# A one-core decoder layer: modulation weights split into a part ahead of the chunks and a part during them

## The chip, the cores and the metric

The kernel runs on one core of one Trainium2 chip. The metric is the device time in microseconds (us) of one execution, as the median of repeated runs. All data is float32; large products are made from split operands (a high and a low part in the 32-bit form that TensorE reads at once), small ones in plain float32.

## The reference, cut to what matters

The input is a prompt of 2048 tokens and a sample batch of 8 sequences of 8 tokens, width 1024, one layer. A conditioning vector per sequence (9 rows in all) is turned into six rows of modulation, which shift, scale and gate the two sub-layers:

```python
mod = c @ w_ada + b_ada                       # w_ada: 1024 x 6144
sh1, sc1, g1, sh2, sc2, g2 = jnp.split(mod, 6, axis=-1)
u = x * (1.0 + sc1[:, None]) + sh1[:, None]
proj = u @ w_in                               # w_in: 1024 x 1536, columns p | xr | gr
y_pool, new_pool = _pool_mixer(p, pool_buf, n_prev, w_pool, pool_scale)
xc, new_conv = _causal_conv(xr, conv_buf, w_conv, b_conv)
h_seq, h_last = _rg_lru(xc, h0, w_a, b_a, w_x, b_x, lam)
mix = jnp.concatenate([y_pool, h_seq * jax.nn.gelu(gr)], axis=-1) @ w_out
x = _layer_norm(ALPHA * x + (1.0 + g1[:, None]) * mix, ln1_g, ln1_b)
u2 = x * (1.0 + sc2[:, None]) + sh2[:, None]
x = _layer_norm(ALPHA * x + (1.0 + g2[:, None]) * _hier_moe(u2, ...), ln2_g, ln2_b)
```

Only `sh1` and `sc1` (2048 of the 6144 columns of `w_ada`) are needed before the input projection. The other four rows are first used after the output projection.

## The kernel before, in words

Five engines run five instruction lists that meet at semaphores. SP issues all direct loads and stores, in program order: while SP waits for one thing, nothing behind that wait is issued. The stages are:

1. **Modulation.** `w_ada` comes in as 12 groups of 512 columns (2 MB each) in three buffers (L328, L346), `w_in` in four loads of 1.5 MB between them (L340, L343). PE multiplies the 9 rows of `c` by each group (`ada`, L1511), DVE adds the bias (L1004) and then adds 1 to scales and gates (L1007, L1008). PE turns `sh1` and `sc1` so that a channel lies on a partition.
2. **Sample.** PE projects the 64 sample tokens, and one more row that carries `sh1`, straight from the unsplit `w_in` (L1602), turns the result, and runs the sample's gates (L1558) and pooling products (L1565). In the meantime ACT, DVE and POOL split `w_in` into a high part (L708) and low parts (L1034, L589).
3. **Chunks.** The prompt goes through `mixers` in 8 chunks of 256 tokens. In a chunk PE makes 12 projections of 8 x 3 products each (L1537 to L1539); I call their places orders 0 to 11. Orders 0 to 3 give `xr`, 4 to 7 give `p`, 8 to 11 give `gr`. Gate products stand before orders 8 and 9, pooling products after orders 9, 10 and 11, and the next chunk's `x` is turned at the end (L1484). ACT evacuates every projection (L729, L736) in order; PE may be two orders ahead of it. DVE runs the recurrence of chunk i mostly during chunk i + 1: three groups of `lru_coefficients` and scan (L1072, L1117), then the convolution of chunk i + 1 (L1058), then the fourth group (its last instruction is L1118). POOL multiplies h by the gate (L603), whose semaphore is `ylru_ready`.
4. **SP in the chunks.** One trip of SP's loop is `load_x(i + 1)` (L371), `store_y(i)` (wait L375, stores L377: it needs all four `ylru_ready` of chunk i) and two stores of zeros (L386).
5. **Behind the chunks.** In the last chunk ACT splits `w_out` (`out_hi`, L760: the first four pieces wait until four loads of `w_out` are in), POOL and DVE make its low parts (L618, L1112). Then come the output projection with layer norm and router, the experts and the last layer norm. This part is not touched.

The places that the steps below touch are SP's list, `ada` and `mixers` of PE, and ACT's `chunk(i, last=True)`:

Of the kernel before, what the change touches and what calls it, by code (L numbers as in the profile page):

```python
# [5 lines left out]
P = 128  # L6
D = 1024
KD = D // P
# [3 lines left out]
C = 256  # L12
# [22 lines left out]

SLOTS = (2 * NTOK + NE * P - 1) // P
# [53 lines left out]
def build(nc, A):  # L90
    with ExitStack() as ctx:
# [70 lines left out]
        w_ada = [place(ada_arena, 10240 + n * 4096, KD, 512) for n in range(3)]  # L162
        mod = place(ada_arena, 22528, 6 * D)
# [38 lines left out]
        def scratch(n):  # L202
# [30 lines left out]
        cT = sb("cT", [P, KD, NM])  # L233
# [37 lines left out]
            consts c_in vec_in ba_in gates_in gates_zero wpool_in st_in x_loaded xs_loaded w_in_in ada0 ada1 ada2  # L271
            cT_mm cT_ok ada_mm ada_ok mod_ok modT_mm modT_ok vec_mm vec_ok st_mm xsT_mm mod_stored dve_order act_order
# [14 lines left out]
        ada_d = A["w_ada"][0].rearrange("(k p) (g n) -> g p k n", p=P, n=512)  # L287
# [13 lines left out]
        def in_cols(k):  # L301

            return w_in[:, k, :].rearrange("p (q n) -> p q n", n=DH)

        def gate_bank(j, q):

            return 4 + q if j % 2 == 0 else q
# [15 lines left out]
        def _(sp):  # L323

            sp.dma_start(c_rows[0:1, :], A["c_prompt"]).then_inc(S["c_in"], 16)
            sp.dma_start(c_rows[1:NM, :], A["c_sample"]).then_inc(S["c_in"], 16)
            for n in range(3):
                sp.dma_start(w_ada[n], ada_d[n]).then_inc(S[f"ada{n}"], 16)  # L328
            sp.dma_start(mod[0:NM, :], all_parts(A["b_ada"][0], NM)).then_inc(S["ba_in"], 16)
# [7 lines left out]


            w_in_d = A["w_in"][0].rearrange("(k p) n -> p k n", p=P)
            sp.dma_start(w_in[:, 0:2, :], w_in_d[:, 0:2, :]).then_inc(S["w_in_in"], 16)  # L340
            with sp.Fori(1, 4) as j:
                sp.wait_ge(S["w_in_in"], 16 * j)
                sp.dma_start(w_in[:, ds(2 * j, 2), :], w_in_d[:, ds(2 * j, 2), :]).then_inc(S["w_in_in"], 16)  # L343
                for n in range(3):
                    sp.wait_ge(S["ada_mm"], 3 * j + n - 2)
                    sp.dma_start(w_ada[n], ada_d[ds(3 * j + n, 1)].rearrange("a p k n -> p (a k) n")).then_inc(S[f"ada{n}"], 16)  # L346
            sp.dma_start(xin, xp_d[0]).then_inc(S["x_loaded"], 16)
            sp.wait_ge(S["gates_zero"], 1)
            for w, name in ((wa, "w_a"), (wx, "w_x")):
                heads = A[name][0].rearrange("(j q) i o -> q i j o", q=2)  # L350
                for q in range(2):
                    sp.dma_start(w[64 * q:64 * q + 64, :, 64 * q:64 * q + 64], heads[q]).then_inc(S["gates_in"], 16)
            sp.dma_start(wp, A["w_pool"][0].rearrange("g i o -> i g o")).then_inc(S["wpool_in"], 16)

            sp.dma_start(A["out_5"][0][:, 0:PB - DEC_T, :], A["state_pool"][0][:, DEC_T:PB, :]).then_inc(S["out_stored"], 16)
            sp.wait_ge(S["mod_ok"], 1)
            sp.dma_start(mod_d[:, 2 * D:6 * D], mod[0:NM, 2 * D:6 * D]).then_inc(S["mod_stored"], 16)
# [23 lines left out]
            sp.wait_ge(S["pool_evac"], NG)  # L381
            sp.wait_ge(S["ylru_ready"], NG)
            sp.dma_start(yT_d[NT - 1][:, :, 0:NS], yT[:, :, 0:NS]).then_inc(S["y_stored"], 16)
# [4 lines left out]
            with sp.Fori(1, NCH - 1) as i:  # L388
                load_x(i + 1)
                store_y(i)  # L390
                zero_tiles(i)
# [23 lines left out]
            def load_rows():  # L415
# [4 lines left out]
                sp.wait_ge(S["mod_stored"], 16)  # L420
# [140 lines left out]
        def _(pool):  # L561
# [9 lines left out]
            o.did(pool.iota(part_i[:], pattern=[[0, 1]], base=0, channel_multiplier=1, allow_small_or_imprecise_dtypes=True))  # L571
            o.did(pool.memset(wa, 0.0))
# [13 lines left out]
            for k in range(KD // 2):  # L586
                pool.wait_ge(S["win_hi"], k + 1)
                pool.wait_ge(S["ada_mm"], 12)
                pool.tensor_tensor(w_in_lo[:, :, k, :], in_cols(k), w_in_hi[:, :, k, :].bitcast(F32),  # L589
                                   ALU.subtract).then_inc(S["win_lo_pool"], 1)  # L590
# [17 lines left out]
            with pool.Fori(1, NCH) as i:  # L608
                o.enter(i, 1, NG)
                gate_input(i, C)  # L610

                pool.wait_ge(S["y_stored"], 16 * TPC * i - 16 * TPC + 16)
                gate_output(i, C, *by_group)
# [82 lines left out]
        def _(act):  # L696
# [7 lines left out]
            for k in range(KD):  # L704
                act.wait_ge(S["w_in_in"], 16 * (k // 2 + 1))
                if k == KD // 2:
                    act.wait_ge(S["ada_mm"], 10)
                act.activation(w_in_hi[:, :, k, :], in_cols(k), ACT.Copy).then_inc(S["win_hi"], 1)  # L708

            def uT_evac(i):  # L710

                for k in range(KD):
# [84 lines left out]
            for n in range(3):  # L797
                act.wait_ge(S["rows_mm"], n + 1)
                act.activation(rows_s[0:NS + 1, n, :], bank[2 + n][0:NS + 1, :], ACT.Copy).then_inc(S["rows_ok"], 1)
            for n, dst in enumerate((xr_s[:, :, :, CB:CB + DEC_T], p_s[:, :, :, PB:PB + DEC_T], None)):  # L800
# [12 lines left out]
            uT_evac(1)  # L813
# [154 lines left out]
        def _(dve):  # L968
            o = Order(dve, S["dve_order"])

            dve.wait_ge(S["cT_mm"], 1)
            dve.tensor_copy(cT[:], bank[6][:, 0:KD * NM].rearrange("p (k r) -> p k r", r=NM)).then_inc(S["cT_ok"], 1)
# [26 lines left out]
            dve.wait_ge(S["ba_in"], 16)  # L999
            with dve.Fori(0, 4) as j:  # L1000
                for n in range(3):
                    dve.wait_ge(S["ada_mm"], 3 * j + n + 1)
                    cols = mod[0:NM, ds(1536 * j + 512 * n, 512)]
                    dve.tensor_tensor(cols, bank[n][0:NM, :], cols, ALU.add).then_inc(S["ada_ok"], 1)  # L1004
            dve.wait_ge(S["ada_ok"], 12)

            o.step(dve.tensor_scalar(mod[0:NM, SC1:SH2], mod[0:NM, SC1:SH2], 1.0, None, ALU.add))  # L1007
            dve.tensor_scalar(mod[0:NM, SC2:6 * D], mod[0:NM, SC2:6 * D], 1.0, None, ALU.add).then_inc(S["mod_ok"], 1)  # L1008
            dve.wait_ge(S["modT_mm"], 1)
            dve.tensor_copy(modT[:], bank[6][:, 0:2 * KD * NM].rearrange("p (k r) -> p k r", r=NM)).then_inc(S["modT_ok"], 1)  # L1010
# [7 lines left out]
            o.did(dve.memset(eps[:], LN_EPS))  # L1018

# [5 lines left out]
            o.step(dve.tensor_tensor(u_s, bank[7][:, :].rearrange("p (k s t) -> p k s t", k=KD, s=DEC_B),  # L1025
# [3 lines left out]
            dve.wait_ge(S["ada_mm"], 12)  # L1029
            for k in range(KD // 2, KD):  # L1030
                dve.wait_ge(S["win_hi"], k + 1)
                if k == 6:
                    dve.wait_ge(S["mod_stored"], 16)
                dve.tensor_tensor(w_in_lo[:, :, k, :], in_cols(k), w_in_hi[:, :, k, :].bitcast(F32),  # L1034
                                  ALU.subtract).then_inc(S["win_lo_dve"], 1)

            dve.wait_ge(S["win_lo_pool"], KD // 2)
            dve.wait_ge(S["win_lo_dve"], KD // 2)
# [5 lines left out]

            def u_low(i):

                for k in range(KD):
                    dve.wait_ge(S["uT_hi_ok"], KD * (i - 1) + k + 1)
                    dve.scalar_tensor_tensor(uT_lo[:, k, :], bank[turn_bank(k)][:, 0:C], modT[:, KD + k, 0:1],  # L1049
                                             uT_hi[:, k, :].bitcast(F32), ALU.mult, ALU.subtract).then_inc(S["uT_lo_ok"], 1)  # L1050
# [97 lines left out]
            u_low(1)  # L1148
# [16 lines left out]
            o.leave(NCH - 1)  # L1165
            chunk(NCH, last=True)
# [314 lines left out]
        def _(pe):  # L1481
# [19 lines left out]
            def ada(j, first=False):  # L1501

                for n in range(3):
                    if first and n == 2:
                        turn_vectors()
                    pe.wait_ge(S[f"ada{n}"], 16 * (j + 1))
                    if not first:

                        pe.wait_ge(S["ada_ok"], 3 * j + n - 2)
                    for k in range(KD):  # L1510
                        last = pe.matmul(bank[n][0:NM, :], cT[:, k, :], w_ada[n][:, k, :], start=k == 0, stop=k == KD - 1)  # L1511
                    last.then_inc(S["ada_mm"], 1)

            ada(0, first=True)
            with pe.Fori(1, 4) as j:
                ada(j)
            pe.wait_ge(S["mod_ok"], 1)
            for k in range(2 * KD):
# [329 lines left out]
```

## Time and profile before

| what | us |
|---|---|
| median of 3 runs (1369.53 to 1372.69) | 1369.7 |
| the profiled execution, its own time | 1373.82 |
| its span, from the first to the last instruction | 1372.0 |
| start of the first product of chunk 1, in the span | 163.5 |
| one chunk | 43.7 |

Positions are microseconds from the start of the span. PE is TensorE, PEld its weight loads, DVE VectorE, ACT ScalarE, POOL GpSimd, SPq the queue of SyncE. "Granted clock" is the share of TensorE's full clock (1.00 is 2.4 GHz, 0.50 is 1.2 GHz). The wait that ends last in a stretch is what sets its length; the busy time of an engine does not tell that by itself. A plain float32 product shows as two MATMUL instructions.

### The profile page before, as it was taken

The numbers are of one execution on the slowest core, as the hardware profiler recorded it, in microseconds if no ns is written. First come the engines' busy times: TensorE is split into PE (matmuls) and PEld (weight loads), VectorE is DVE, ScalarE is ACT, GpSimd is POOL, SyncE is SP. The second block draws the span as 40 slices with busy tenths as digits, with TensorE's granted clock in tenths as the row PEclk, the third lists the DMA queues.
The fourth block names the chain that finished last, engine by engine and source line by source line (L and its number), as shares of the span: only waits on it lengthen the run. The fifth ranks groups of instructions, "written<-read, shape, count | busy, mean of one in ns | idle before, by whom it ended". The sixth has DMA issues, their size and how long they took to land.

```text
span 1372.0 us, 23166 instructions
## 1 busy us (share of the span) xinstructions
PE 1246.8 (91%) x6695; PEld 979.1 (71%) x6696; DVE 932.1 (68%) x1827; ACT 503.2 (37%) x936; POOL 358.5 (26%) x439
## 2 busy tenths in 40 slices
PE   7796899999999898999999729999999999999596
PEld 1122599999999797788877528888888888888342
DVE  1005559888989898889899986555666556523188
ACT  1010444355344543111111123454555455422175
POOL 0004022122212253121121023443445445532100
PEclk9897899999999999999999859999999999999798
DMA  8992010222202535434334367878998898874673
GB/s 264 388 340 73 1 39 23 69 92 92 81 11 92 187 110 175 153 123 164 143 123 131 114 223 238 226 196 214 275 269 231 243 266 245 243 181 87 186 289 146
DMA packets 119241, 231.36 MB, mean 169 GB/s; under 512 B 11413, under 2 KB 70041, under 8 KB 119157
## 3 DMA queue, kind: packets, MB, share of 16 engines
q1 hardware_dynamic: 105375, 180.50, 38.2%
q0 software_dynamic: 13824, 50.34, 16.0%
q8 instruction: 22, 0.36, 0.1%
q14 instruction: 20, 0.16, 0.0%
HBM read 161.49 MB, written 69.97 MB: 169 GB/s over the span
## 4 chain that ended last, share of the span: by engine, by line
PE 63%; DVE 22%; issue 5%; ACT 4%; DMA 3%; SPq 1%; POOL 1%; DVEq 1%; ACTq 0%; POOLq 0%
PE bank L1537 16%; PE bank L1539 16%; PE bank L1538 16%; PE bank L1484 5%; PE bank L1511 5%; DVE arena L1184 2%; PE bank L1602 2%; DVE arena L1072 2%; DVE ada_arena L1465 1%; DVE arena L1058 1%; DMA arena<-in_w_in 1%; PE bank L1558 1%; PE bank L1673 1%; DVE st L1187 1%; DVE arena L1200 1%
## 5 line engine op out<-in xcount | busy, mean ns | idle before, releaser
L1537 PE MATMUL bank<-parts 128*128 128x256 f32 (+2 forms) x1472 | 512.2, 348 | 19.3 <-DVE parts L1381 10.6
L1539 PE MATMUL bank<-parts 128*128 128x256 f32 (+2 forms) x1472 | 497.2, 338 | 0.0
L1538 PE MATMUL bank<-parts 128*128 128x256 f32 (+2 forms) x1472 | 496.8, 337 | 0.0
L1537 PEld LDWEIGHTS bank<-parts 128*128 128x128 f32 x1472 | 283.1, 192 | 52.4 <-issue 14.9
L1539 PEld LDWEIGHTS bank<-parts 128*128 128x128 f32 x1472 | 282.7, 192 | 28.9
L1538 PEld LDWEIGHTS bank<-parts 128*128 128x128 f32 x1472 | 283.4, 193 | 26.0
L1484 PE MATMUL bank<-ident,arena 128*128 128x128 f32 (+4 forms) x788 | 116.7, 280 | 12.9 <-DMA arena<-u_d,tok_i 6.1
L1484 PEld LDWEIGHTS bank<-ident,arena 128*128 128x128 f32 (+4 forms) x788 | 94.0, 146 | 39.4 <-DVE parts L1049 7.8
L1374 DVE TENSOR_TENSOR parts<-arena,parts x90 | 104.9, 1221 | 15.0 <-ACT parts L886 14.3
L1386 DVE TENSOR_TENSOR arena<-arena,bank 128x256 f32<-128x256 f32 x48 | 20.2, 420 | 133.5 <-ACT arena L896 125.8
L1511 PE MATMUL bank<-ada_arena,cT 128*9 128x512 f32 x192 | 87.0, 616 | 16.4 <-DMA ada_arena<-in_w_ada 16.4
L603 POOL TENSOR_TENSOR arena<-arena 128x256 f32<-128x256 f32 (+1 forms) x36 | 26.1, 728 | 270.0 <-DVE h_last L1118 247.3
L886 ACT ACTIVATE parts<-arena x90 | 88.7, 1057 | 0.2 <-issue 0.2
L662 POOL DMA_INDIRECT y_d<-arena,tok_out x48 | 84.3, 1756 | 16.5 <-issue 16.5
L896 ACT ACTIVATE arena<-bank 128x256 f32<-128x256 f32 x48 | 18.4, 384 | 178.0 <-PE bank L1539 173.4
L729 ACT ACTIVATE arena<-bank,proj_b 128x256 f32<-128x256 f32 x64 | 30.4, 475 | 139.2 <-PE bank L1539 139.2
L1511 PEld LDWEIGHTS bank<-ada_arena,cT 128*9 128x9 f32 x192 | 17.7, 93 | 84.0 <-issue 84.0
L1397 DVE TENSOR_SCALAR arena<-bank,wslot 128x512 f32<-128x512 f32 x48 | 36.0, 749 | 49.1 <-PE bank L1539 46.3
L1381 DVE TENSOR_TENSOR parts<-bank,parts 128x512 fp32r<-128x512 f32 x96 | 61.8, 685 | 9.5 <-ACT parts L891 6.9
L659 POOL COPY tok_out<-tok_i 128x1 int32 (+1 forms) x48 | 15.6, 324 | 194.5 <-DMA y_d<-arena,tok_out 152.5
L906 ACT ACTIVATE arena<-bank,wslot 128x512 f32<-128x512 f32 x48 | 33.0, 689 | 79.7 <-PE bank L1539 75.2
L1537 PE MATMUL bank<-parts,y_arena 128*128 128x512 f32 (+1 forms) x144 | 59.5, 413 | 2.1 <-POOL y_arena L624 2.1
(254 smaller groups left out, 1864.8 us busy)
## 6 DMA issues: line engine op xcount, KB each, us to landing
ada_arena<-in_w_ada SPq DMA_DIRECT2D x12, 2048.0 KB, 11.0
arena<-in_w_gate SPq DMA_DIRECT2D x16, 1024.0 KB
arena<-in_w_up SPq DMA_DIRECT2D x16, 1024.0 KB
arena<-in_w_down SPq DMA_DIRECT2D x16, 1024.0 KB
y_d<-zero SPq DMA_DIRECT2D x17, 512.0 KB, 6.2
arena<-in_x_prompt SPq DMA_DIRECT2D x8, 1024.0 KB, 7.1
yT_d<-arena SPq DMA_DIRECT2D x16, 512.0 KB, 4.6
arena<-yT_d SPq DMA_DIRECT2D x16, 512.0 KB, 5.7
```

The lines of the kernel that those rows point to most:

```text
L662: pool.indirect_dma_start(out=y_d, out_offset=bass.IndirectOffsetOnAxis(ap=tok_out[b][:, 0:1], axis=0), in_=y_sb[b], in_offset=None, compu ...
L729: act.activation(dst, bank[2 + m % 2][:, 0:C], ACT.Identity, bias=proj_b[:, m:m + 1]).then_inc(S["proj_evac"], 1)
L886: act.activation(part(w_hi, e & 1, n), raw_part(e & 1, n), ACT.Copy).then_inc(S["w_hi"], 1)
L906: act.activation(y_sb[b][:, 0:512], bank[5][:, :], ACT.Copy, scale=wslot[:, ds(s, 1)]).then_inc(S["y_act"], 1)
L1374: dve.tensor_tensor(part(w_lo, e & 1, n), raw_part(e & 1, n), part(w_hi, e & 1, n).bitcast(F32), ALU.subtract).then_inc(S["w_lo"], 1)
L1381: dve.tensor_tensor(xT_lo[:, k, :], bank[h][:, :].rearrange("p (k n) -> p k n", n=P), xT_hi[:, k, :].bitcast(F32), ALU.subtract).then_inc( ...
L1397: dve.tensor_scalar(y_sb[b][:, 512:1024], bank[6][:, :], wslot[:, ds(s, 1)], None, ALU.mult).then_inc(S["y_dve"], 1)
L1484: return pe.transpose(out, in_, ident[0:rows, 0:rows])
L1511: last = pe.matmul(bank[n][0:NM, :], cT[:, k, :], w_ada[n][:, k, :], start=k == 0, stop=k == KD - 1)
L1537: pe.matmul(out, x_hi, w_hi, start=start, stop=False)
L1538: pe.matmul(out, x_hi, w_lo, start=False, stop=False)
L1539: return pe.matmul(out, x_lo, w_hi, start=False, stop=stop)
```

## The change

`w_ada` is now read in three groups of 2048 columns. Group 0 (`sh1`, `sc1`) comes in ahead of the chunks in four loads of two k each. A product of 32 columns of `cT` (9 used) by 512 columns writes to partitions 32j to 32j + 31 of one bank, for j = 0 to 3, so that a group of 2048 columns fills one bank. Groups 1 and 2 come in one k at a time (1 MB, one buffer `w_ada`), and are multiplied in `late_ada`, between orders of chunks 1 to 7: four steps in chunk 1, after orders 5, 7, 9 and 11, and two steps in each of chunks 2 to 7, after orders 1 and 8. They accumulate in banks 4 and 5, so the gate products use banks 0, 1, 6, 7. `w_in` comes in six pieces of 1 MB, in the order in which the sample's projections use them, and is split by these pieces. The first chunk's `x` is turned around the sample's projections, and the sample's gates and pooling products stand inside chunk 1, before order 2 (`sample`). In the last chunk, after DVE's sums for the two late groups (`late_ok`), eight small stores write them out, and one piece of `w_out` (k = 6), whose place they held, is loaded behind these stores.

```diff
+            for n in range(4):
+                sp.dma_start(w_ada0[:, 2 * n:2 * n + 2, :], ada_d[0][:, 2 * n:2 * n + 2, :]).then_inc(S[f"ada{n}"], 16)
...
+            sp.wait_ge(S["cT_mm"], 1)
             sp.dma_start(xin, xp_d[0]).then_inc(S["x_loaded"], 16)
+            for n, (q, h) in enumerate(IN_ORDER):
+                if n == 2:
+                    load_mixer_weights()
+                sp.dma_start(in_half(q, h), w_in_d[:, 4 * h:4 * h + 4, q, :]).then_inc(S[f"w_in{n}"], 16)
...
+            load_x(2)
+            sp.wait_ge(S["p_free"], NG)
+            sp.wait_ge(S["xr_free"], NG)
+            load_ada(1, 0)
+            for n in range(2):
+                load_bias(mod_late[n], n + 1, "bl_in")
+            for n, (g, k) in enumerate(((2, 0), (1, 1), (2, 1), (1, 2))):
+                sp.wait_ge(S["ada_mm"], n + 2)
+                load_ada(g, k)
...
+            store_y(1)
+            zero_tiles(1)
+            with sp.Fori(2, NCH - 1) as i:
                 load_x(i + 1)
+                sp.wait_ge(S["ada_mm"], 2 * i + 2)
+                load_ada(2, i)
+                sp.wait_ge(S["ada_mm"], 2 * i + 3)
+                load_ada(1, i + 1)
                 store_y(i)
                 zero_tiles(i)
...
             load_x(NCH)
-            for k in (4, 5, 6):
+            sp.wait_ge(S["ada_mm"], 2 * NCH)
+            load_ada(2, KD - 1)
+            zero_tiles(NCH - 1)
+            sp.wait_ge(S["ada_mm"], 2 * NCH + 1)
+            for k in (4, 5):
                 load_out(k, "w_out_in")
-            zero_tiles(NCH - 1)
             sp.wait_ge(S["y_stored"], 16 * TPC * (NCH - 2) + 16)
+            sp.wait_ge(S["late_ok"], 1)
+            for n in range(2):
+                for j in range(4):
+                    sp.dma_start(mod_rows[n + 1, j], mod_late[n][CW * j:CW * j + NM, :]).then_inc(S["mod_stored"], 16)
             sp.wait_ge(S["out_evac"], 3)
             load_out(7, "w_out_in")
+            sp.wait_ge(S["mod_stored"], 16 * 8)
+            load_out(6, "w_out_in")
...
+            dve.wait_ge(S["bl_in"], 128)
+            dve.wait_ge(S["ada_mm"], 2 * NCH + 1)
+            for n in range(2):
+                o.did(mod_sum(mod_late[n], bank[4 + n][:, :], n + 1))
+            o.wait()
+            dve.memset(spare[0:1, 0:1], 0.0).then_inc(S["late_ok"], 1)
             chunk(NCH, last=True)
...
+            def ada(k, g, w, start, stop):
+                row = c_now[:] if k is None else cT[:, k, :]
+                for j in range(4):
+                    last = pe.matmul(bank[(2, 4, 5)[g]][CW * j:CW * j + CW, :], row, w[:, DH * j:DH * j + DH], start=start, stop=stop)
+                return last
...
+            def late_ada(i, order):
+                if isinstance(i, int) and i == 1:
+                    steps = {5: (0, 1, 1), 7: (0, 2, 2), 9: (1, 1, 3), 11: (1, 2, 4)}
+                else:
+                    k = KD - 1 if isinstance(i, int) else None
+                    steps = {1: (k, 1, 2 * i + 1), 8: (k, 2, 2 * i + 2)}
+                if order in steps:
+                    k, g, n = steps[order]
+                    pe.wait_ge(S["ada_in"], 16 * n)
...
+                    ada(k, g, w_ada, k == 0, k == KD - 1).then_inc(S["ada_mm"], 1)
...
-            pe.wait_ge(S["proj_evac"], 3 * NG)
-            gates(0, range(NG), NS, first=True)
-            for g in range(NG):
-                pool_group(0, g, NS, first=True)
-            pe.wait_ge(S["gates_evac"], 2 * NG)
-            turn_chunk(1, first=True)
...
+            mixers(1, lambda: turn_chunk(2), sample=sample_mixers)
+            with pe.Fori(2, NCH - 1) as i:
                 mixers(i, lambda: turn_chunk(i + 1))
+            mixers(NCH - 1, lambda: turn_chunk(NCH))
```

The order of the instructions shows it at two places. The first is SP's loop over the chunks, before (names in brackets are the semaphores waited for):

```order
L371 ISA [waits xT_ready]
L371 DMA arena<-in_x_prompt 128x2x1024
L374 ISA
L377 ISA [waits ylru_ready,pool_evac]
L377 DMA yT_d<-arena 1024x1x128
L377 ISA
```

and now, where L388 is the load of x, L400 a load of one k of a late group, L394 the store of a chunk's output and L404 a store of zeros:

```order
L388 ISA [waits xT_ready]
L388 DMA arena<-in_x_prompt 128x2x1024
L423 ISA
L400 ISA [waits ada_mm]
L400 DMA arena<-in_w_ada 128x2048
L425 REGISTER_ALU
L400 ISA [waits ada_mm]
L400 DMA arena<-in_w_ada 128x2048
L391 ISA
L394 ISA [waits ylru_ready,pool_evac]
L394 DMA yT_d<-arena 1024x1x128
```

Both late loads of a trip stand between its load of x and its wait for `ylru_ready`; behind that wait are, as before, the stores, and then the next trip's load of x and late loads.

The second is PE's list behind order 8 of a chunk in its loop. Before (L1539 is the last product of the order, L1557 the wait for the convolution, L1558 the gate products for groups 2 and 3):

```order
L1539 MATMUL bank<-parts 128x256
L1553 REGISTER_ALU
L1557 REGISTER_ALU [waits xc_ready]
L1558 MATMUL bank<-arena 128x256 [waits gates_evac]
L1557 REGISTER_ALU
```

and now (L1604 is the last product of the order, L1576 the late products, L1623 the gate products):

```order
L1604 MATMUL bank<-parts 128x256
L1647 ISA
L1576 MATMUL bank<-arena,c_now 32x512 [waits c_now,ada_in]
L1576 MATMUL bank<-arena,c_now 32x512 x3
L1618 REGISTER_ALU
L1622 REGISTER_ALU [waits xc_ready]
L1623 MATMUL bank<-arena 128x256 [waits gates_evac]
```

Four float32 products have come in between, and the first of them waits for its load. The gate products and orders 9 to 11 stand behind it.

## Rows read from the trace of the kernel before

**Rows 1.** The page: busy time of each engine.

```profile
PE 1246.8 (91%) x6695; PEld 979.1 (71%) x6696; DVE 932.1 (68%) x1827; ACT 503.2 (37%) x936; POOL 358.5 (26%) x439
```

**Rows 2.** The chain of waits up to chunk 1: start, us, what.

```profile
44.27 64.00 PE bank L1511 x144
...
125.44 23.21 PE bank L1602 x48
```

**Rows 3.** The timeline of PE up to chunk 1.

```profile
9.94 16.01 PE L1511 MATMUL bank<-ada_arena,cT 128*9 128x512 f32 x32 [5.36 <-DMA ada_arena<-in_w_ada]
...
152.07 1.24 PE L1558 MATMUL bank<-arena 128*128 128x64 f32 x8 [2.29 <-ACT arena L809]
...
160.06 3.69 PE L1484 MATMUL bank<-ident,arena 128*128 128x128 f32 x16
163.48 0.58 PE L1537 MATMUL bank<-parts 128*128 128x256 f32 x1
```

**Rows 4.** The timeline of SP's queue at the start: start, us, line, operation.

```profile
1.56 4.75 SPq L328 DMA_DIRECT2D ada_arena<-in_w_ada  x3
...
11.51 0.26 SPq L331 DMA_DIRECT2D arena<-in_b_conv  x1
...
14.42 0.60 SPq L336 DMA_DIRECT2D arena<-in_x_sample  x1
```

**Rows 5.** Stretches: PE, PEld, DVE, ACT, POOL busy, granted clock, DMA share, GB/s.

```profile
40.00:42.00 2.00, 0.00 (x0) 0.00 (x0) 0.00 (x0) 1.59 (x2) 0.00 (x0) 0.50 1.05 388
...
47.00:48.00 1.00, 1.00 (x2) 0.14 (x1) 0.00 (x0) 0.00 (x0) 0.00 (x0) 0.50 1.05 389
48.00:49.00 1.00, 1.00 (x3) 0.18 (x2) 0.00 (x0) 0.00 (x0) 0.00 (x0) 0.81 1.03 383
```

**Rows 6.** The timeline of DVE while the modulation is made.

```profile
53.49 0.68 DVE L1004 TENSOR_TENSOR ada_arena<-bank,ada_arena 9x512 f32 x1 [18.08 <-PE bank L1511]
```

**Rows 7.** The timeline of ACT at the start of chunk 1.

```profile
164.28 1.28 ACT L787 ACT_TABLE_LOAD   x1
```

**Rows 8.** The timeline of SP's queue in chunk 1.

```profile
179.00 0.44 SPq L371 DMA_DIRECT2D arena<-in_x_prompt  x1
```

**Rows 9.** A stretch in chunk 1, columns as in rows 5.

```profile
183.00:184.00 1.00, 1.00 (x10) 1.00 (x10) 0.93 (x3) 0.00 (x0) 0.00 (x0) 1.00 0.51 205
```

**Rows 10.** The timeline of PE in chunk 2, up to the start of chunk 3.

```profile
207.50 0.38 PE L1537 MATMUL bank<-parts 128*128 128x256 f32 x1 [0.16 <-issue]
...
235.22 1.02 PE L1558 MATMUL bank<-arena 128*128 128x256 f32 x4
...
251.16 0.38 PE L1537 MATMUL bank<-parts 128*128 128x256 f32 x1
```

**Rows 11.** The timeline of POOL in chunk 2.

```profile
235.06 0.73 POOL L603 TENSOR_TENSOR arena<-arena 128x256 f32<-128x256 f32 x1 [12.11 <-DVE h_last L1118]
```

**Rows 12.** The timeline of SP's queue in chunk 2.

```profile
236.03 1.39 SPq L377 DMA_DIRECT2D yT_d<-arena  x2
237.63 2.62 SPq L386 DMA_DIRECT2D y_d<-zero  x2
240.80 0.91 SPq L371 DMA_DIRECT2D arena<-in_x_prompt  x1
```

**Rows 13.** A stretch in chunk 2, columns as in rows 5.

```profile
247.00:248.00 1.00, 1.00 (x6) 0.47 (x5) 0.94 (x7) 0.94 (x3) 0.00 (x0) 1.00 0.17 66
```

**Rows 14.** What SP's queue waited for: us in total, times, longest.

```profile
SPq L375 <- POOL arena L603: 251.2, 7, 56.3
```

**Rows 15.** The timeline of ACT in chunk 8.

```profile
493.75 1.05 ACT L760 ACTIVATE parts<-arena 128x1024 fp32r<-128x1024 f32 x1
```

**Rows 16.** The timeline of POOL in chunk 8.

```profile
497.47 0.74 POOL L603 TENSOR_TENSOR arena<-arena 128x256 f32<-128x256 f32 x1 [12.10 <-DVE h_last L1118]
498.16 9.89 POOL L618 TENSOR_TENSOR parts<-arena,parts 128x1024 fp32r<-128x1024 f32 x4
```

**Rows 17.** Issues of DMA: KB each, median us to landing.

```profile
arena<-in_w_out SPq DMA_DIRECT2D x8, 512.0 KB, 3.7
```

More of the change, by code:

```diff
@@ L160, in build @@
         row_d, row_e = at(18600, DH), at(18056, DH)
-        w_ada = [place(ada_arena, 10240 + n * 4096, KD, 512) for n in range(3)]
-        mod = place(ada_arena, 22528, 6 * D)
+        w_ada0 = ada_at(0, KD, ADA)
+        w_ada = at(2048, ADA)
+        mod0 = ada_at(24576, DH)
+        mod_late = [at(8768 + n * DH, DH) for n in range(2)]
         c_rows = at(0, D)
@@ L299, in turn_bank, with in_half, half @@
             return (0, 1, 6, 7)[k % 4]
[L301 to L303 removed]
+        def in_half(q, h):
+            return w_in[:, 4 * h:4 * h + 4, q * DH:(q + 1) * DH]
+        def half(w, q, h):
+            return w[:, q, 4 * h:4 * h + 4, :]
         def gate_bank(j, q):
[L307 removed]
+            return q if j % 2 == 0 else 6 + q
         def part(w, buf, n):
@@ L701, in _, with in_hi, uT_evac @@
             o.did(act.activation(sp_t[:, 1, :], sp_t[:, 0, :], ACT.Exp, scale=-1.0))
[L704 to L712, printed above, removed]
+            def in_hi(n):
+                act.wait_ge(S[f"w_in{n}"], 16)
+                act.wait_ge(S["ada_mm"], 1)
+                act.activation(half(w_in_hi, *IN_ORDER[n]), in_half(*IN_ORDER[n]), ACT.Copy).then_inc(S["win_hi"], 1)
+            def uT_evac(i, rows=range(KD)):
+                for k in rows:
                     act.wait_ge(S["xT_ready"], KD * (i - 1) + k + 1)
@@ L997, in _ @@
                     o.did(dve.memset(inv_cnt[:, g, t:t + 1], 1.0 / min(w, t + 1)))
[L999 to L1010, printed above, removed]
+            o.did(dve.memset(one_a[:], 0.0))
+            o.wait()
+            o.did(dve.memset(one_a[64:P, 0:1], 1.0))
+            o.did(dve.memset(one_a[0:64, 1:2], 1.0))
+            o.did(dve.memset(one_a[:, 2:3], 1.0))
             dve.wait_ge(S["st_mm"], 1)
@@ L1499, in _ @@
             pe.wait_ge(S["cT_ok"], 1)
[L1501 to L1518, printed above, removed]
-                last = turn(bank[6][:, k * NM:(k + 1) * NM], mod[0:NM, k * P:(k + 1) * P], NM)
-            last.then_inc(S["modT_mm"], 1)
+            def ada(k, g, w, start, stop):
+                row = c_now[:] if k is None else cT[:, k, :]
+                for j in range(4):
+                    last = pe.matmul(bank[(2, 4, 5)[g]][CW * j:CW * j + CW, :], row, w[:, DH * j:DH * j + DH], start=start, stop=stop)
+                return last
+            turn_vectors()
             pe.wait_ge(S["st_in"], 48)
@@ L1580, in mixers @@
                         pool_group(i, order - 2 * NG - 1, C)
+                    if turn_next is not None:
+                        late_ada(i, order)
                 pool_group(i, NG - 1, C)
@@ L1583, in mixers, with turn_chunk @@
                     turn_next()
-            def turn_chunk(i, first=False):
+            def turn_chunk(i, rows=range(KD), first=False):
                 pe.wait_ge(S["x_loaded"], 16 * i)
-                for k in range(KD):
+                for k in rows:
                     if not (first and k < 4):
                         pe.wait_ge(S["uT_lo_ok"], KD * (i - 1) + k - 3)
-                    if k == 2:
+                    if k == 2 and not first:
                         pe.wait_ge(S["pool_evac"], NG * i)
```

182 lines of the change are left out of this document (119 added, 63 removed).

## The prediction

> **What bounds the kernel now.** The page gives PE 91% of the span [rows 1], but this is an average over stages, so I read it by stage: first the chain of waits, then the timelines of each engine around the places that the change touches, then SP's own queue. Up to chunk 1 the chain runs almost wholly through two things: 144 instructions of the modulation's products in 64.0 us, and 48 of the sample's projections in 23.2 us [rows 2]. The reader is to see that the products of the modulation run back to back: 64.0 / 144 = 0.44 us each, so that stage is bound by PE and, at 388 GB/s with all DMA engines busy [rows 5], almost as much by the loads. The first product of chunk 1 starts at 163.5 [rows 3]. In the chunks PE is the bound: chunk 2 starts at 207.5, chunk 3 at 251.2 [rows 10], 43.7 us apart with PE hardly idle. SP's queue looks idle there: it spends 251 us in 7 waits for POOL's h times gate [rows 14]. I take that line as the key to this change: these waits cost nothing before, since only a load of x stands behind them, but they are places where a new load can get stuck.
>
> **The change, part by part.** Times are positions in the span; what the profiled execution adds around its span (1.8 us) stays. It took 4.1 us more than the median, so I apply the differences to the median, 1369.7.
>
> *Start.* The ten small loads that stood behind the modulation weights now stand ahead: 11.5 to 15.0 on SP, 3.5 us [rows 4]. The first load was issued at 1.56 [rows 4] and its products began at 9.94 [rows 3]; now 13.5. Each further pair of k is 2.1 MB, 5.4 us at 388 GB/s [rows 5]: the fourth lands at 29.7. What the four column tiles do to a product is not in this trace, where all products of the modulation use one and the same tile. Bounds for one k (four products, eight instructions): one behind the other, 8 x 0.44 = 3.6 us; all four tiles at the same time, 2 x 0.44 = 0.9 us. I take 2.2: if PE starts instructions strictly in order, and the two of one product follow each other because they use the same columns, then only the second of one product runs beside the first of the next, five slots of 0.44 for a k that stands alone, four in a longer row. The last pair then costs 8 slots, 3.5 us, to 33.2. The sum on DVE, 0.7 us [rows 6], four turns, the copy and the operands of the sample: 4 us, an estimate. The sample's projections stay, 23.2 us [rows 2], with half of the turns of x, 1.8 of 3.7 us [rows 3], between them: 62.2. From their end (125.44 + 23.21 = 148.65) to the first gate product at 152.07 are 3.4 us of turns, evacuation and table load [rows 2, 3]; that distance now leads to the first product of chunk 1: 65.6, and 1.4 for a stretch at 1.2 GHz, **67** in place of 163.5. The loads of x and `w_in` cover nothing more: about 17 MB from 5.1 on are in by 50. The split of `w_in` by ACT, DVE and POOL lies under the sample's projections.
>
> *Chunk 1.* It took 44.0 us (163.5 to 207.5) [rows 3, 10]. The sample's gate and pooling products come in: 152.07 to 160.06, 8.0 us [rows 3]. Behind them order 2 must wait until ACT, before it can evacuate order 0, has made the sample's roots, which begin with a table load of 1.28 us [rows 7]: 3 us. Four late steps of 2.2: 8.8. Their loads are in time: a load of 1 MB with an empty queue, issued at 179.0, is over before 184 [rows 8, 9], 4.6 us, and two orders take 6 us (nine and a set of gate products take 27.7 [rows 10]). In all 64 us, so chunk 2 starts at **131** in place of 207.5: 76.5 us won.
>
> *Chunks 2 to 7.* Here the place in SP's list decides. The load for the step after order 8 of chunk i stands behind `store_y(i - 1)`, which waits for the recurrence of chunk i - 1; that ends well inside chunk i. In chunk 2 POOL's last product starts at 235.06, released by DVE's scan [rows 11]; SP stores at 236.03, issues the zeros at 237.63 and x at 240.80 to 241.71 [rows 12]. DVE's list is untouched, so this remains 28.5 us and more behind the chunk's start (207.5). The late load follows at about 242, behind 3 MB of which the last bytes move at 247.2 (DMA share 0.17 in that microsecond) [rows 13]; its own 1.05 MB takes 2.7 us at 388 GB/s [rows 5]: landed 249.9, **42.5 us after the chunk's start**. PE is at order 8's end at 235.22 [rows 10], 27.7 after the start (30 with the first late step). So it stands still for 12 to 13 us, with gate products and orders 9 to 11 queued behind. From 235.22 to the start of the next chunk are 15.9 us [rows 10], with work of ACT and DVE that hangs on orders 8 to 11, so none of it moves ahead. The clock falls in such a gap: it was 0.50 before the products of the modulation restarted at 44.27 [rows 2, 5] and came back between 48 and 49 [rows 5]; 4.5 us at half speed are 2 us, of which an idle wait for ACT takes some: 1.5. A chunk now takes 42.5 + 2.2 + 15.9 + 1.5 = **62.1**, in place of 43.7. The step after order 1 costs nothing: it lies ahead of the stand. Six chunks: 6 x 18.4 = 110 us lost.
>
> *Last chunk.* ACT reached the first split of `w_out` at 493.75 [rows 15]; it needs four loads. The fourth is now issued behind DVE's two late sums, which stand behind the last scan (about 497.3, POOL's product follows at 497.47 [rows 16]). Two sums of 0.7 [rows 6]: 499; eight stores of 0.3 each [rows 4] and their landing: 503.7; a load of `w_out`, 3.7 us [rows 17]: 507.5. ACT, and PE two orders later, stand for 14 us. POOL's low parts, in the chain of waits from 498.16 [rows 16], now start at 508.5: **10 us lost**. Bounds 4 (the late part of the chunk absorbs some) and 15.
>
> *At nothing:* the other gate banks (order 10 waited for the same evacuations by way of ACT's order), `c_now` on POOL (its h products come much later), the pieces of the bias.
>
> **Sum:** -76.5 + 110 + 10 = +44, 1369.7 + 44 = **1414 us**.
>
> A rule of the Trainium skill bears on the tiles. The rows show only 0.44 us per instruction in one tile [rows 2]. "TensorE: Matmul & The Clock Gate", section "Part 3: Packing small matmuls — row/col tiling", states that matmuls on different column tiles start about 4 ns apart and run at the same time, with 2.38 times the speed measured for three tiles. By it the sum would be that of the second rival below; no row here shows it.
>
> **The rivals.**
> - *The tiles run one behind the other.* For it: every row shows PE's products in a row. A pair of k takes 7.0 us, more than its load: start 8.5 later; chunk 1 longer by 4 x 1.4, six chunks by 1.4 each: +22.5, **1436**.
> - *All four tiles run at the same time* (0.9 us for a k): start 1.7 sooner, ten steps 1.3 shorter each: -15, **1399**. The rule above would give this.
> - *The late loads don't get stuck* (the other side: faster). If the load for order 8 has landed 30 us after the chunk's start, PE never stands, and a chunk takes 43.7 + 2 x 2.2 = 48.1: -76.5 + 26.4 + 10 = -40, **1330**. For it: DMA engines are idle in most of a chunk, and SP waits there anyway. Against it: the list of SP, and POOL's release at 235 in a chunk that starts at 207.5. It decides from a landing before 30 on; break-even is a chunk of about 54.8.
> - *The stand is there but short* (about 55 us a chunk), and start and chunks cancel: **1370**.
>
> **How the numbers follow.** A measurement can tell about 0.3% (4 us) from no change. Chances: forecast 0.35, one behind the other 0.33, all at the same time 0.19, no stand 0.10, cancelled 0.03. So faster 0.10, the same 0.03, slower 0.87. The three cases with the stand span 1399 to 1436; 2 us of error in the stand count six times, 12 us on either side: range 1387 to 1448. The faster case stays outside with 0.10.
>
> **What would show it.** Right: first product of chunk 1 near 67, chunk 2 near 131; in chunks 2 to 7 an idle gap of PE of 12 to 13 us, ended by the load of `w_ada`, with a granted clock of 0.50 behind it; SP's store of the chunk's output ahead of that load. In chunk 8 ACT waits some 14 us for a load of `w_out`. The duration of a late step tells between the tile cases: 0.9, 2.2 or 3.6 us. Wrong: chunks below 50 us apart; a gap ended by something else than that load; or a start above 80, if the load queue rather than PE sets it.

## The result and the profile after

The changed kernel takes **1402.96 us** (median of 4 runs, 1400.1 to 1404.28), the kernel before in the same series 1370.87 (4 runs): the ratio is 1.0231, 95% interval 1.0213 to 1.025. It is slower, as forecast, and in the range, 11 us below the forecast's 1414. The profiled execution took 1402.68 with a span of 1400.6, 28.6 more than the span before.

The page, busy time of each engine (compare [rows 1]), and its group and issue line of the late products:

```profile
PE 1196.8 (85%) x6683; PEld 971.6 (69%) x6684; DVE 910.0 (65%) x1821; ACT 500.7 (36%) x934; POOL 361.4 (26%) x447
...
L1576 PE MATMUL bank<-arena,c_now 128*32 128x512 f32 x80 | 15.0, 833 | 69.1 <-DMA arena<-in_w_ada 69.1
...
arena<-in_w_ada SPq DMA_DIRECT2D x16, 1024.0 KB, 5.3
```

PE has 50 us less work and the kernel takes longer. The second line says why: ahead of this one group PE stood 69.1 us, for the load of `w_ada`. The group holds the late steps of chunks 2 to 6 (10 steps of 8 instructions); with chunk 7, the view of PE's waits from 125 to 560 has all six stands:

```profile
PE bank L1576 <- DMA arena<-in_w_ada: 83.4, 6, 14.3
```

The timeline of PE at the start, up to the first product of chunk 1 (compare [rows 3]):

```profile
12.93 3.64 PE L1576 MATMUL bank<-ada_arena,cT 128*32 128x512 f32 x16 [2.51 <-DMA ada_arena<-in_w_ada]
18.84 3.24 PE L1576 MATMUL bank<-ada_arena,cT 128*32 128x512 f32 x16 [2.27 <-DMA ada_arena<-in_w_ada]
23.82 1.92 PE L1576 MATMUL bank<-ada_arena,cT 128*32 128x512 f32 x16 [1.74 <-DMA ada_arena<-in_w_ada]
29.17 3.64 PE L1576 MATMUL bank<-ada_arena,cT 128*32 128x512 f32 x16 [3.42 <-DMA ada_arena<-in_w_ada]
...
63.31 0.55 PE L1602 MATMUL bank<-parts 128*128 128x256 f32 x1 [2.49 <-ACT arena L869]
```

Stretches in the third and in the fourth of these pairs of k (PE, PEld, DVE, ACT, POOL busy, granted clock, DMA share, GB/s):

```profile
23.90:25.70 1.80, 1.80 (x16) 0.34 (x16) 0.00 (x0) 0.00 (x0) 0.00 (x0) 1.00 1.00 419
29.20:32.00 2.80, 2.80 (x16) 0.56 (x16) 0.00 (x0) 0.00 (x0) 0.00 (x0) 0.50 1.02 388
```

The same 16 instructions (two k) take 1.92 us at clock 1.00 and 3.64 at 0.50. At full clock that is 0.96 per k, a little over two instructions of 0.44, where one tile alone needs eight: the four column tiles run at the same time.

PE in chunk 2, from its first product to that of chunk 3 (compare [rows 10]):

```profile
125.47 0.38 PE L1602 MATMUL bank<-parts 128*128 128x256 f32 x1
...
168.42 1.94 PE L1576 MATMUL bank<-arena,c_now 128*32 128x512 f32 x8 [13.88 <-DMA arena<-in_w_ada]
...
186.99 0.38 PE L1602 MATMUL bank<-parts 128*128 128x256 f32 x1 [0.17 <-issue]
```

SP's queue in the same chunk (compare [rows 12]), and POOL's last product of h and gate, which it waits for (compare [rows 11]):

```profile
154.11 1.27 SPq L394 DMA_DIRECT2D yT_d<-arena  x2
155.42 2.75 SPq L404 DMA_DIRECT2D y_d<-zero  x2
158.54 1.06 SPq L388 DMA_DIRECT2D arena<-in_x_prompt  x1
159.88 11.06 SPq L400 DMA_DIRECT2D arena<-in_w_ada  x2
```

```profile
153.30 0.74 POOL L649 TENSOR_TENSOR arena<-arena 128x256 f32<-128x256 f32 x1 [12.10 <-DVE h_last L1184]
```

The reader is to see the order: h times gate, then the stores of chunk 1, then x, and only then, 34.4 us after the chunk began, the load for which PE had been standing since 154.54 (168.42 - 13.88), 29 us after the chunk began. The first number of the last SP row is the load that PE stands for; the row's second issue, at its end, is the one for the next chunk. Stretches around the stand, columns as above:

```profile
160.00:168.40 8.40, 0.00 (x0) 0.00 (x0) 0.08 (x1) 0.00 (x0) 0.00 (x0) 0.50 0.93 334
168.40:170.00 1.60, 1.58 (x8) 0.20 (x8) 0.00 (x0) 0.00 (x0) 0.00 (x0) 0.50 0.00 0
170.00:172.00 2.00, 2.00 (x9) 1.42 (x6) 0.00 (x0) 0.46 (x1) 0.00 (x0) 0.57 0.41 53
172.00:180.00 8.00, 7.81 (x59) 7.26 (x58) 2.49 (x9) 5.27 (x11) 3.15 (x5) 1.00 0.31 121
```

From 160.0 to 168.4 no engine computes (DVE 0.08 us) while the DMA engines are busy, then the products restart at half clock and have the full one back at about 172. In the chain of waits the step appears every 61.5 us: at 168.42, 229.91, 291.29, 352.73, 414.09 and 475.78.

The stand of 13.9 us thus has two parts: 5.3 us in which the load is not yet issued (154.54 to 159.88), and 8.5 us in which it is under way (159.88 to 168.42). The loads of this line took 4.8 us at the least from issue to landing (median 5.3, longest 8.9), so some 3.7 us of the second part are, by an estimate from 8.5 and 4.8, the zeros and x that it shares the DMA engines with.

The last chunk: PE's first product, and ACT's first split of `w_out` (compare [rows 15]):

```profile
500.52 0.58 PE L1602 MATMUL bank<-parts 128*128 128x256 f32 x1 [0.68 <-ACT arena L881]
```

```profile
532.36 1.06 ACT L808 ACTIVATE parts<-arena 128x1024 fp32r<-128x1024 f32 x1 [14.15 <-DMA arena<-in_w_out]
```

The chain of waits there, start, us, what:

```profile
521.93 1.41 DVE arena L1075 x2
...
526.02 1.47 DMA mod_d<-arena
527.51 4.83 DMA arena<-in_w_out
```

DVE's two late sums, the last of the eight stores, the load of `w_out`: the order that the change wrote. The first layer norm (DVE) of the kernel before, then of the changed one, gives the last boundary:

```profile
545.05 1.28 DVE L1180 TENSOR_TENSOR arena<-bank,ada_arena 128x512 f32<-128x512 f32 x2
```

```profile
579.76 1.28 DVE L1251 TENSOR_TENSOR arena<-bank,ada_arena 128x512 f32<-128x512 f32 x2
```

From these boundaries, with chunk 8 of the kernel before starting at 476.23:

| stage | forecast | measured | difference before to after |
|---|---|---|---|
| up to chunk 1 | 67 for 163.5 | 63.31 for 163.48 | -100.2 |
| chunk 1 | 64 for 44.0 | 62.2 for 44.0 | +18.1 |
| six chunks, 2 to 7 | +110 | 375.1 for 268.7 | +106.3 |
| last chunk | +10 | 79.2 for 68.8 | +10.4 |
| first layer norm to the end | 0 | 820.84 for 826.95 | -6.1 |
| sum (span) | +43.5 | | +28.6 |

Both kernels spend some 6 us more in the last of the six chunks than in the others, so 375.1 and 268.7 are more than six times 61.5 and 43.7.

### The profile page after: what moved, and what is told of

It is laid out like the page before. It is cut to its first block, busy times and chain, and to the rows that moved or that the text cites. A ratio compares the mean times of both kernels' runs of the same rounds, so it can differ in the third digit from the quotient of the medians.

```text
span 1400.6 us, 23078 instructions
## 1 busy us (share of the span) xinstructions
PE 1196.8 (85%) x6683; PEld 971.6 (69%) x6684; DVE 910.0 (65%) x1821; ACT 500.7 (36%) x934; POOL 361.4 (26%) x447
## 4 chain that ended last, share of the span: by engine, by line
PE 51%; DVE 28%; DMA 6%; ACT 6%; issue 6%; SPq 3%; POOL 0%; DVEq 0%; ACTq 0%; POOLq 0%
PE bank L1602 13%; PE bank L1604 13%; PE bank L1603 13%; PE bank L1555 4%; DVE arena L1138 4%; DMA arena<-in_w_ada 4%; DVE arena L1124 3%; DVE arena L1183 2%; DMA ada_arena<-in_w_ada 2%; DVE arena L1255 2%; PE bank L1688 2%; ACT parts L762 2%; DVE ada_arena L1536 1%; PE bank L1576 1%; PE bank L1623 1%
## 5 line engine op out<-in xcount | busy, mean ns | idle before, releaser
L1604 PE MATMUL bank<-parts 128*128 128x256 f32 (+2 forms) x1472 | 498.7, 339 | 0.0
L1604 PEld LDWEIGHTS bank<-parts 128*128 128x128 f32 x1472 | 284.4, 193 | 28.8
L1164 DVE SCALAR_TENSOR_TENSOR arena<-arena 128x241 f32<-128x241 f32 x32 | 17.4, 544 | 119.1 <-PE bank L1632 117.7
L1576 PE MATMUL bank<-arena,c_now 128*32 128x512 f32 x80 | 15.0, 833 | 69.1 <-DMA arena<-in_w_ada 69.1
L825 ACT ACTIVATE arena<-bank,half_b 128x256 f32<-128x256 f32 (+1 forms) x72 | 29.2, 447 | 113.3 <-PE bank L1623 112.7
```

The costliest lines, as they stand in the source:

```text
L1604: return pe.matmul(out, x_lo, w_hi, start=False, stop=stop)
```

## The experiments

Each kernel was timed against the kernel before in the same series (medians there 1371.88 and 1371.11). Unless said otherwise it is the changed kernel with one edit. The edits are shown in part; `...` stands for lines left out. Where an expectation names a kernel, `e1_load_ahead` is experiment 1 and `e5_one_load` experiment 2.

**1. The loads ahead of the stores.** SP's trip is turned by half: each late load stands ahead of `store_y`.

```diff
-            store_y(1)
-            zero_tiles(1)
             with sp.Fori(2, NCH - 1) as i:
-                load_x(i + 1)
                 sp.wait_ge(S["ada_mm"], 2 * i + 2)
                 load_ada(2, i)
+                store_y(i - 1)
+                zero_tiles(i - 1)
+                load_x(i + 1)
                 sp.wait_ge(S["ada_mm"], 2 * i + 3)
                 load_ada(1, i + 1)
-                store_y(i)
-                zero_tiles(i)
...
-            load_x(NCH)
             sp.wait_ge(S["ada_mm"], 2 * NCH)
             load_ada(2, KD - 1)
+            store_y(NCH - 2)
+            zero_tiles(NCH - 2)
+            load_x(NCH)
```

> The changed kernel with SP's list turned by half a trip: the load for the step after order 8 of chunk i is issued as soon as the step after order 1 has read the buffer, ahead of the stores and zeros of chunk i - 1 and of the next x. Nothing else moves. Theory A (the stand of PE in chunks 2 to 7 comes from the place of that load behind SP's wait for ylru_ready): no gap is left, a chunk takes 43.7 + 2 x 0.96 = 45.6 us in place of 61.4, so 6 x 15.8 = 95 us less than the changed kernel: about 1308 us. Theory B (the stand comes from the traffic: the loads and stores of a chunk don't get through beside each other): the gap stays for the most part, 1380 us or more. Theory C (the late products themselves cost the time on PE): nothing changes, 1403.

Measured: **1309.01 us**, ratio 0.9544 (0.9519 to 0.9569). SP's queue and PE in chunk 2:

```profile
128.95 0.35 SPq L400 DMA_DIRECT2D arena<-in_w_ada  x1
150.55 1.32 SPq L394 DMA_DIRECT2D yT_d<-arena  x2
```

```profile
150.73 1.06 PE L1576 MATMUL bank<-arena,c_now 128*32 128x512 f32 x8
151.72 1.99 PE L1623 MATMUL bank<-arena 128*128 128x256 f32 x8
```

The load is issued 8.7 us behind the last turns of x (120.24) in place of 35.9 (123.98), 27 us earlier, and PE passes the step without a wait, at full clock. The chain shows the step at 150.80, 196.80, 242.78 and so on to 380.46: 45.9 us a chunk in place of 61.5, and 6 x 15.5 = 93 of the 94 us won. The stand, its cold clock included, is what made the change slower; without it the change is 4.6% faster than the kernel before. The edit takes away two things at once, the late issue and the transfers that the load had beside it; experiment 3 tells them apart in part. What the products wait for now, in total from chunk 2 to the last:

```profile
PE bank L1602 <- ACT arena L777: 10.4, 1, 10.4
```

That one is the last chunk's wait, experiment 7.

**2. One load in place of sixteen.** Only `load_ada(1, 0)` is left; every step uses its data, so the late shift and scale are not the reference's.

```diff
-                sp.wait_ge(S["ada_mm"], 2 * i + 2)
-                load_ada(2, i)
-                sp.wait_ge(S["ada_mm"], 2 * i + 3)
-                load_ada(1, i + 1)
...
-                    pe.wait_ge(S["ada_in"], 16 * n)
+                    pe.wait_ge(S["ada_in"], 16)
```

> The changed kernel with one late load only: all sixteen late steps multiply by the piece that came in first (the late rows of modulation are then not those of the reference), so 15 loads of 1 MB and their waits are gone, the products stay. Theory A: as without a stand, 1308 us; what it is below e1_load_ahead is what 15 MB of loads beside the chunks cost in contention, under 5 us. Theory B: also 1308, but then e1_load_ahead stays above 1380. Theory C: 1403, since all products are still there.

Measured: 1309.17 us, ratio 0.9551 (0.9512 to 0.9591), the same as experiment 1 (the first layer norm starts at 482.13 and 482.90). Fifteen loads of 1 MB beside the chunks, issued as early as in experiment 1, cost under 1 us. Theories A and B both forecast this number; what speaks against B is that experiment 1, which has all the loads and stores of the changed kernel, has no stand either.

**3. The zeros behind the late load.** Half way to experiment 1: the stores of y keep their place ahead of the late load, the two stores of zeros go behind it.

```diff
             store_y(1)
-            zero_tiles(1)
...
                 load_ada(2, i)
+                zero_tiles(i - 1)
...
                 store_y(i)
-                zero_tiles(i)
```

> The changed kernel with the two stores of zeros of a trip moved behind the late load of the next trip; the wait for ylru_ready stays ahead of the load. Theory A: the load is still held until 28.5 us after the chunk's start, but goes out some 3 us sooner and with 1 MB less ahead of it: the gap shrinks from 14 to about 10.5 us, 6 x 3.5 = 21 us less, about 1382. Theory B (traffic alone): the same 1 MB of some 4 MB, but then the gap should shrink by the whole of what was queued, and the run of e1_load_ahead would not lose its gap. Below 1360 the zeros would be the cause.

Measured: 1389.5 us, ratio 1.0133 (1.0103 to 1.0163): 13.5 below the changed kernel, where 21 were expected. SP's queue and PE in chunk 2:

```profile
149.58 1.27 SPq L394 DMA_DIRECT2D yT_d<-arena  x2
151.21 0.96 SPq L388 DMA_DIRECT2D arena<-in_x_prompt  x1
152.44 1.05 SPq L400 DMA_DIRECT2D arena<-in_w_ada  x1
```

```profile
161.21 1.93 PE L1576 MATMUL bank<-arena,c_now 128*32 128x512 f32 x8 [11.21 <-DMA arena<-in_w_ada]
...
180.25 0.38 PE L1602 MATMUL bank<-parts 128*128 128x256 f32 x1 [0.22 <-issue]
```

The load follows the stores of y by 2.9 us in place of 5.8, and the stand shrinks from 13.9 to 11.2. From issue to the step it takes 8.8 us (8.5 in the changed kernel): the zeros no longer stand ahead of it in the list, but are under way with it. And from the step to the next chunk are 19.0 us where there were 18.6. Over the six steps (161.21 to 459.06) a chunk takes 59.6 us: 1.9 us each are won. So with the same transfers under way around it, a load issued 2.9 us sooner shortens the stand by 2.7 and the chunk by 1.9: the time of issue is a cause by itself. A load that is issued as late as in the changed kernel, but into an empty queue, was not tried; what the transfers beside it add stays the estimate of 3.7 us above.

**4. One tile for all four products.** All four write to partitions 0 to 31, into one sum, so the modulation is not the reference's; a product that fills the rest of the bank comes with each group's first step.

```diff
+                if start:
+                    pe.matmul(bank[(2, 4, 5)[g]][:, :], ident[:], w[:, 0:DH], start=True, stop=True)
                 for j in range(4):
-                    last = pe.matmul(bank[(2, 4, 5)[g]][CW * j:CW * j + CW, :], row, w[:, DH * j:DH * j + DH], start=start, stop=stop)
+                    last = pe.matmul(bank[(2, 4, 5)[g]][0:CW, :], row, w[:, DH * j:DH * j + DH],
+                                     start=start and j == 0, stop=stop and j == 3)
```

> The changed kernel with all four products of a k in column tile 0 (partitions 0 to 31 of the bank, summed over each other, so the modulation is not that of the reference; one more product per group, 1 us each, fills the other partitions). Same number of instructions, same loads. If the four tiles really run at the same time, this takes it away: a k goes from 0.96 to 3.5 us at full clock; start 8 us later, chunk 1 longer by 4 x 2.5, each of the six chunks by 2.6 (part of it at half clock): about 1403 + 8 + 10 + 16 + 3 = 1440. If a tile's place buys nothing (products run one behind the other anyway): 1403 to 1406.

Measured: 1448.42 us, ratio 1.0544 (1.0507 to 1.0581), 45 above the changed kernel and 8 above the 1440 expected. The chain of waits, the start and steps in chunks 1 and 2 (L1578 is the product of the step in this kernel):

```profile
15.25 28.75 PE bank L1578 x64
...
129.67 3.55 PE bank L1578 x8
...
190.07 6.07 PE bank L1578 x8
```

Against the same steps of the changed kernel's chain:

```profile
113.11 0.99 PE bank L1576 x8
...
168.42 1.94 PE bank L1576 x8
```

3.55 for 0.99 us at full clock: four tiles at once are 3.6 times as fast as one behind the other. The eight instructions in one tile take 0.44 us each, as in the kernel before [rows 2], so writing to one place adds nothing of its own. The start is 9.9 later (73.19 for 63.31) and a chunk takes 64.9 in place of 61.5.

**5. No late steps.** Neither late loads nor late products, and no wait for them; DVE's sums and the rest of the last chunk stay. One more product at the start fills bank 5, which the sums read.

```diff
-            load_ada(1, 0)
...
-                sp.wait_ge(S["ada_mm"], 2 * i + 2)
-                load_ada(2, i)
-                sp.wait_ge(S["ada_mm"], 2 * i + 3)
-                load_ada(1, i + 1)
...
+            pe.matmul(bank[5][:, :], ident[:], mod0, start=True, stop=True)
...
-                if order in steps:
+                if False:
```

> The changed kernel without the sixteen late loads and without the sixteen late steps of four column products, so the late shift and scale are not the reference's; the late sums and the wait of the last chunk stay. Theory (a step costs its 1.0 us on TensorE's path and a load costs only through the stand): e5_one_load's 1309.2 less 16 x 1.0 = 1293. Theory that the steps lie beside waits of TensorE: 1309. Theory that half of each step was hidden beside weight loads: 1301.

Measured: 1302.47 us, ratio 0.9493 (0.9472 to 0.9515); 9 us above the 1293 that I thought likeliest. The turns of x in chunks 2 and 7:

```profile
162.19 1.61 PE L1543 MATMUL bank<-ident,arena 128*128 128x128 f32 x8 [0.43 <-DVE parts L1091]
```

```profile
381.10 1.61 PE L1543 MATMUL bank<-ident,arena 128*128 128x128 f32 x8 [0.43 <-DVE parts L1091]
```

(381.10 - 162.19) / 5 = 43.8 us a chunk, as before the change, against 46.0 with the steps (experiments 1 and 2): a step costs **1.1 us**, its whole duration, nothing of it hidden. At that price sixteen steps are 17.6 us, and the profiled execution is 5.1 shorter than that of experiment 2 (spans 1301.2 and 1306.3). The traces show where most of the missing 12.5 us are. About 3.8 are lost up to the turns of x in chunk 2 (162.19 for 164.98, where six steps are gone): the start is 0.7 later (62.67 for 61.96), with the product that was added there, the granted clock from 64 to 66 is 0.50 where it is 1.00 in experiment 2, and PE waits 0.97 us for x. From the first layer norm (469.08 for 482.13) to the end it takes 832.1 us in place of 824.2, in code that is the same, and most of that is one stand of PE among the experts, which experiment 2 does not have:

```profile
923.16 0.79 PE L1591 MATMUL bank<-parts 128*128 x1 [7.17 <-DVE parts L1433]
```

The mean clock from 923 to 930 is 0.76. This kernel computes with another late modulation, by which the router may send other rows to the experts; that this is the reason was not tried.

**6. The gate banks alone**, in the kernel before.

```diff
-            return 4 + q if j % 2 == 0 else q
+            return q if j % 2 == 0 else 6 + q
...
                 pe.wait_ge(S["d_ready"], NG * i + g + 1)
+                if g == 0:
+                    pe.wait_ge(S["gates_evac"], 2 * NG * i + 2 * NG)
```

> The kernel before with two things of the change alone: the gate products of the even channel groups in banks 0 and 1 and of the odd ones in banks 6 and 7, and the pool product's wait for the scalar engine's reading of the gates. Theory (costed at nothing: TensorE comes to that wait after ACT has read the gates): 1371, the same. Rival (TensorE stands at the new wait in each of the eight chunks): each us of stand per chunk adds 8, so 1379 for one.

Measured: 1371.55 us against 1371.11, ratio 1.0004 (0.999 to 1.0017). The same: costed at nothing, rightly.

**7. Experiment 1 with the late sums early.** DVE makes them in chunk 7, behind the convolution of chunk 8's lower channels (`u_low`).

```diff
                 if not last:
                     u_low(i + 1)
+                    if behind_low is not None:
+                        behind_low()
...
-            dve.memset(spare[0:1, 0:1], 0.0).then_inc(S["late_ok"], 1)
+            chunk(NCH - 1, behind_low=late_sums)
             chunk(NCH, last=True)
```

> e1_load_ahead, and VectorE adds up the late modulation in chunk 7, behind the lower convolution of the last chunk, in place of after chunk 7. Theory (the scalar engine's 10.4 us wait for a w_out piece behind the late sums, which TensorE then waits for, is all that the last chunk lost): 10 us under e1_load_ahead's 1309.0, so 1299, and no wait of over 2 us for in_w_out on the scalar engine's side. Rival (the two sums, 2.8 us of VectorE, stand in chunk 7's own chain, and the last chunk waits for something else right behind): 1303 to 1309.

Measured: **1299.34 us** (1295.9 to 1302.36), ratio 0.9479 (0.9451 to 0.9508), the best of all here. What ACT waited for in the last chunk, first of experiment 1, then of this one:

```profile
ACT parts L808 <- DMA arena<-in_w_out: 14.2, 1, 14.2
```

```profile
ACT arena L777 <- PE bank L1609: 19.6, 8, 5.6
ACT y_arena L815 <- DMA arena<-yT_d: 16.1, 1, 16.1
ACT parts L808 <- DMA yT_d<-arena: 3.0, 1, 3.0
```

In this window, 395 to 475, no wait for `in_w_out` is left. ACT now waits 16 us somewhere else, for a load from `yT_d`, but the first layer norm starts at 473.47 in place of 482.90: 9.4 us are won. The chain shows the last chunk ending on DVE's recurrence, as it does in the kernel before.

## Why the prediction was right, point by point

**The stand in chunks 2 to 7 was right, in mechanism and in size.** Landing 42.5 us after the chunk's start: measured 168.42 - 125.47 = 42.95. The gap of 12 to 13 us: 13.9. Late step 2.2: 1.94, but for another reason (below). From the step's end to the next chunk 15.9 + 1.5 = 17.4: 16.6. In all 62.1 against 61.5. Experiment 1 issues the load early and wins back 93 us. Experiment 3, with the same transfers beside the load, shows the time of issue as a cause by itself. The transfers have a part too, as the forecast had it (it put the load behind 3 MB): some 3.7 of the 13.9 us by the estimate above. The view that gave it away was the one of SP's waits [rows 14], not the page.

**The last chunk was right:** +10 against +10.4, with 14.15 us of ACT's wait where 14 were forecast. Experiment 7 gives 9.4 of it back at the first layer norm, 9.7 in the median.

**"At nothing" was right** for the gate banks (experiment 6).

**The term that was mis-sized is the duration of a late step, "I take 2.2".** The forecast supposed strict order on PE, with one half of each product beside its neighbour. Measured is 0.96 to 1.1 us at full clock, the lower bound of 0.9: rows and experiment 4 both say that all four tiles run at once, as the second rival had it. The rule of the Trainium skill, "TensorE: Matmul & The Clock Gate", section "Part 3: Packing small matmuls — row/col tiling", agrees with this trace; its factor is 2.38 for three tiles, here it is 3.6 for four. I gave the rule's case 0.19 since every row before showed products in one tile, and those rows could not speak for or against it. Its time, 1399, is nearer to 1403 than the forecast's: the forecast was in the range with the wrong one of its three cases.

**Other terms hid this in part, and that is luck.** At the start the last pair took 3.64 us, at half clock, where 3.5 at full clock were forecast: a wrong duration and a clock that was not forecast cancel there. In the six stands the step is 1.2 us shorter than forecast at full clock (0.99 for 2.2). The cold clock adds 0.95 in the step and 0.7 behind it, 1.65 for the forecast's 1.5, and the load lands 0.45 later; what is left of the 1.2 is the 0.6 between 62.1 and 61.5. The rest of the start was charged too long: the sample's projections and turns end at 59.7 in place of 62.2, and the 1.4 us of cold clock ahead of chunk 1 are not there, which makes 63.3 for 67. In chunk 1 the cold clock comes instead: stretches of the changed kernel, columns as above,

```profile
66.00:68.00 2.00, 2.00 (x11) 2.00 (x11) 1.79 (x8) 0.00 (x0) 0.00 (x0) 0.50 0.00 0
70.00:72.00 2.00, 2.00 (x20) 2.00 (x18) 0.00 (x0) 0.00 (x0) 0.00 (x0) 1.00 0.00 0
```

so that of the 4.8 us which four shorter steps should have saved only 1.8 show: 62.2 for 64. Experiment 3 has the same instructions up to there, its clock from 63 to 72 is 1.00, and its chunk 1 takes 58.8 us (62.14 to 120.93): the cold clock costs 3.4. The wait of order 2 for ACT's roots, forecast 3 us, is 2.86.

**The 6 us behind the chunks were not forecast, and most of them are not shown to be an effect of the change.** From the first layer norm to the end, the same code took 827.0 us before, 820.8 after, 824.2 in experiment 6 (whose order is the old one), 823.3 in experiment 1, 821.5 in experiment 3 and 820.7 in experiment 7. Up to the experts' first product, which in each trace follows a wait of 9 us for DVE, it was 277.4 and 276.4 us in the two executions with the old order, and 275.0 to 275.2 in the changed kernel and experiments 1 and 3 (272.5 in experiment 7), so 1 to 2 us may belong to the change. From there to the end the two orders overlap: 549.6 and 547.7, against 545.9, 548.2 and 546.2. That is a scatter of some 4 us between profiled executions; what sets it stays open.

**The sum.** The forecast's +43.5 is 14.9 above the +28.6 of the spans: 3.7 of the start, 1.8 of chunk 1, 3.7 of the six chunks, 6.1 behind the chunks, less 0.4 of the last chunk. The medians are only 11 us apart (1414 and 1403), because the profiled execution of the kernel before took 4.1 us more than the median that the forecast was added to. The mis-sized step is in the terms of chunk 1 and of the six chunks; the 3.7 of the start come from the sample's part and its clock.

## What to carry to other kernels

When work is moved to where an engine has room, read the list of the queue that feeds it, not only that engine's: a load behind another stage's store is as late as that store, and here the place of one load was worth 94 us, nearly all of the 100 that the split won ahead of the chunks. Ask of each wait that "costs nothing" what a new instruction behind it would cost. And when a duration is between bounds that no row separates, look for the nearest rule before splitting the difference: experiment 4 priced it in one run.

## What the runs showed of the hardware that I had not expected

- Plain float32 products in four column tiles of 32 run at the same time: 0.99 us for four products of 32 x 512 at full clock, 3.55 in one tile.
- The granted clock differs between executions of the same instructions. Ahead of chunk 1 PE stood 2.49 us in the changed kernel and 2.48 in experiment 3, whose lists are the same up to there; from 66 to 68 the clock was 0.50 in the one and 1.00 in the other, and chunk 1 took 62.2 and 58.8 us. Sums at this scale are uncertain by some 3 us for that alone.
- In chunk 2 the late load of 1 MB, issued at 159.88 behind the zeros and x, was at its step 8.5 us later; in experiment 3, with the zeros issued behind it, 8.8 us later. Its place in the list moved the time of its issue and not the time that it took.
